# A hybrid decoder layer on eight cores: joining the stages in front of the gates, and how the down weights are cast

**Trace summary.** One profiled execution on the slowest core, in us unless ns is written; L12 is line 12 of the kernel. 1 busy time (PEld: TensorE's weight loads), 2 busy tenths in 40 slices (PEclk: granted clock), 3 DMA queues, 4 the chain that ended last, 5 costly groups with the idle time before them and its releaser, 6 DMA issues.

```text
span 3638.7 us, 42919 instructions; the slowest of 8 cores (3569.7 to 3638.7 us)
## 1 busy us (share of the span) xinstructions
PE 2802.5 (77%) x14602; PEld 1385.6 (38%) x14864; DVE 1111.7 (31%) x1498; ACT 848.0 (23%) x1703; POOL 635.0 (17%) x716
## 2 busy tenths in 40 slices
PE   3999996695557999999968995774478988888840
PEld 2344442342223444444434553442234443444410
DVE  5211103324553111111124553453223322323227
ACT  5000004445553111111104332341011211111100
POOL 0000000002222121111200010001223433333310
PEclk9999998896667999999979997996789999999975
DMA  8999999999999999999996558416897699898999
GB/s 226 110 113 119 116 118 114 112 126 110 110 112 120 127 140 133 122 127 122 127 206 148 130 120 77 87 48 81 216 290 237 216 270 312 239 256 241 271 312 311
DMA packets 105000, 597.80 MB, mean 164 GB/s; under 512 B 31815, under 2 KB 48327, under 8 KB 75600
## 3 DMA queue, kind: packets, MB, share of 16 engines
q0 software_dynamic: 71264, 482.51, 75.6%
q1 hardware_dynamic: 33536, 112.54, 11.5%
HBM read 1023.25 MB, written 251.41 MB: 350 GB/s over the span
## 4 chain that ended last, share of the span: by engine, by line
PE 58%; DMA 23%; DVE 7%; issue 6%; ACT 5%; another core or an unknown queue 1%; DVEq 0%; POOL 0%; SPq 0%; ACTq 0%; POOLq 0%
DMA s_wgu<-wguB,s_widx 11%; PE p_psC L481 6%; PE p_psG L936 6%; PE p_psG L931 6%; PE p_PM L1178 4%; PE p_psGt L1879 4%; PE p_psUp L1879 4%; PE p_psQ L662 3%; ACT s_P L815 3%; PE p_psA L467 3%; PE p_psYa L944 3%; PE p_psYc L941 3%; PE p_psB L472 3%; DMA s_yyH<-ysS 3%; DMA s_wdn<-wdnB,s_widx 2%
## 5 line engine op out<-in xcount | busy, mean ns | idle before, releaser
L1879 PE MATMUL p_psGt<-s_wgu,s_XeT 128*128 x986 | 263.7, 424 | 130.9 <-DMA s_wgu<-wguB,s_widx 123.3
L936 PE MATMUL p_psG<-s_xnT,s_wr 128*128 128x512 bf16 x1002 | 231.4, 381 | 9.1 <-DMA s_wr<-w_ring 8.0
L1894 PE MATMUL p_psY<-s_wdn,s_actT 128*128 x966 | 224.0, 381 | 17.1 <-DMA s_wdn<-wdnB,s_widx 15.1
L1178 PE MATMUL p_PM<-s_wmix,s_mgt 128*128 128x512 bf16 x994 | 232.5, 386 | 4.8 <-issue 2.5
L931 PE MATMUL p_psG<-s_xnT,s_wr 128*128 128x512 bf16 x1000 | 231.2, 381 | 3.2 <-DVEq L94 2.0
L1879 PE MATMUL p_psUp<-s_wgu,s_XeT 128*128 x988 | 226.8, 379 | 1.1
L481 PE MATMUL p_psC<-s_u,s_diag 128*128 128x512 bf16 x968 | 214.5, 378 | 16.1 <-DVE s_u L511 14.8
L1962 DVE TENSOR_TENSOR s_hact<-p_psUp,s_sg 128x512 bf16<-128x512 f32 x63 | 43.6, 691 | 579.0 <-PE p_psUp L1879 579.0
L1879 PEld LDWEIGHTS p_psGt<-s_wgu,s_XeT 128*128 128x128 bf16 x1008 | 106.3, 107 | 264.3 <-issue 182.8
L976 DVE TENSOR_TENSOR s_s<-p_psYc,s_s 128x512 f32<-128x512 f32 x64 | 44.2, 691 | 521.0 <-PE p_psYc L941 521.0
L238 POOL DMA_DIRECT2D wguB<-w_gu x128 | 64.7, 510 | 620.3 <-PE p_PM L1264 191.4
(11 more groups left out here) (284 smaller groups left out, 4100.4 us busy)
## 6 DMA issues: line engine op xcount, KB each, us to landing
wguB<-w_gu POOLq DMA_DIRECT2D x128, 1024.0 KB, 38.5
s_wr<-w_ring POOLq DMA_DIRECT2D x82, 512.0 KB, 24.3
wdnB<-w_dnA POOLq DMA_DIRECT2D x32, 1024.0 KB, 38.7
s_xtA<-x SPq DMA_DIRECT2D x16, 1024.0 KB, 8.3
s_hD<-x SPq DMA_DIRECT2D x16, 1024.0 KB, 5.9
h2S<-s_hD SPq DMA_DIRECT2D x16, 1024.0 KB, 7.7
s_yyH<-ysS POOLq DMA_DIRECT2D x16, 1024.0 KB, 28.4
s_htH<-h2S SPq DMA_DIRECT2D x12, 1024.0 KB, 16.3
```

The source lines that it names most:

```text
L936: m = pe.matmul(psG1[nb][:], wg1[:, kc, :], xnT[:, kc, ns], start=(kc == 0), stop=(kc == KC - 1))
L1178: m = pe.matmul(out[:], mgt[t % NG3][:, kc, :], wmix[cg][:, kc, :], start=(kc == 0), stop=(kc == KC - 1))
L1879: m = pe.matmul(ps[:], XeT[i % 2][:, kc, :], wgu8[:, bass.ds(off + 2 * (kc * 2 * DE + o), 2 * DE)].bitcast(BF16), start=(kc == 0), stop=(k ...
L1894: m = pe.matmul(psY[n % 3][:], actT[i % 2][:, fc, :], wdn8[:, bass.ds(off + 2 * (fc * D + cg * 512), 1024)].bitcast(BF16), start=(fc == 0) ...
```

**Old kernel.**

- time, median of 3 runs: 3680.2 us (3659.46 to 3683.06)
- profiled execution, slowest core: span 3638.7 us; the record gives no time of its own for it, and it lies apart from the three timed runs
- spans of the 8 cores: 3569.7 to 3638.7 us, granted clock 0.890 to 0.900
- TensorE busy: 2802.5 us, 77%
- VectorE, ScalarE, GpSimd busy: 1111.7, 848.0, 635.0 us
- DMA, GpSimd's queue: 482.51 MB, 75.6% of the 16 engines
- DMA, the hardware queue: 112.54 MB, 11.5%
- stage C, 1142 to 1826 us: 684 us: TensorE busy 665.95, DMA share 0.97
- stage M, 1826 to 1925 us: 99 us: TensorE busy 59.69, DMA share 1.01
- map of stage G, 2541 to 2605 us: 64 us: TensorE busy 20.04, DMA share 0.70
- stage H, 3500 to 3638 us: 138 us: TensorE busy 0, DMA share 0.98

**Reference program.**

```python
def conformer_conv(a, b, dw_w, dw_b, ln_g, ln_b, w_out):
    u = a * jax.nn.sigmoid(b)
    u = lax.conv_general_dilated(
        u, dw_w.astype(u.dtype), window_strides=(1,), padding=[(CONV_WIDTH - 1, 0)],
        dimension_numbers=('NWC', 'WIO', 'NWC'), feature_group_count=CONV_CH) + dw_b
    u = jax.nn.silu(layer_norm(u, ln_g, ln_b))
    return u @ w_out
...
# sliding_window_gqa: 16 query heads of 64 on 2 key/value heads, rms norm of q and k,
# blocks of 128 queries against 256 keys, bias, window of 128, sinks in the softmax
    s = s * (HEAD_DIM ** -0.5) + bias
    s = jnp.where(valid[None, :, None, None], s, NEG)
    m = jnp.maximum(s.max(axis=-1, keepdims=True), sink)
    p = jnp.exp(s - m)
    p = p / (p.sum(axis=-1, keepdims=True) + jnp.exp(sink - m))
    o = jnp.einsum('bnkgqs,bnskd->bnqkgd', p.astype(vb.dtype), vb)
...
# reference
        xn = rms_norm(h, norm_mix_g[l])
        proj = xn @ w_in[l]
        ca, cb, q, k, v, gl = jnp.split(proj, splits, axis=-1)
        y_conv = conformer_conv(ca, cb, ...)
        y_attn = sliding_window_gqa(q, k, v, ...) @ w_attn_out[l]
        g = jax.nn.sigmoid(gl.reshape(B, T, N_BRANCHES, D))
        merged = g[:, :, 0] * y_conv + g[:, :, 1] * y_attn
        h = h + merged @ w_mix_out[l]
        h = h + memory_cross_attention(...)
        h = h + hierarchical_moe(...)      # per expert: (silu(x @ w_g) * (x @ w_u)) @ w_down
```

**Modification.** The front joins stage A with the projections of q, k and v, block of 512 tokens by block. The attention core and the convolution become one stage: the convolution's matmuls are cut into 256 steps of at most 8 matmuls, and after each step comes a piece of attention (a score, a transposition or a product with v). The convolution's result goes to DRAM as float32 (`convS`), while GpSimd adds its sums and sums of squares over the chunks; the gate stage loads it again, and normalises it there. The sigmoids there and in the convolution become tanh(x/2), with factors of 0.5 folded in elsewhere. Of the down weights a quarter, not a half, is cast in DRAM; the rest is gathered as float32 and cast on the way. The gate and up weights are cast and gathered in two halves, and the order of casts changes: 59 pieces before the gate stage (101 before), 48 in it (48), 53 in stage D (11). The diff, cut to its core:

```diff
-HDN = 2 * D
+HDN = D
+HGU = KC * DE
...
-CH_CONV, CH_V, CH_K, CH_Q, CH_C, CH_M, N_CH = 0, 16, 17, 18, 26, 74, 82
+CH_V, CH_K, CH_Q, CH_CONV, CH_C, CH_M, N_CH = 0, 1, 2, 10, 26, 74, 82
...
+        self.wguB = [self.dscratch("wguB%d" % s, [NE * 128, HGU], BF16) for s in range(2)]
...
+        self.convS = self.dscratch("convS", [8, 4, 128, 512], F32)
...
-            self.stage_a(es)
-            self.stage_conv(es)
-            self.stage_conv_norm()
-            self.stage_attn_proj(es)
-            self.stage_attn_core()
+            self.stage_front(es)
+            self.stage_attn_conv()
             self.att_es.close()
-            self.stage_c()
+            self.stage_gate()
...
+            if RING <= i < CH_CONV:
+                self.pool.dma_start(out=self.wextra[i - RING][:].rearrange("p k c -> p (k c)"),
+                                    in_=self.I['w_ring'][i]).then_inc(self.extra_loaded[i - RING], 16)
+                continue
...
+                r0, s = ex * 128 + 64 * (m % 2), m // 2
+                pool.dma_start(out=self.wguB[s][r0:r0 + 64, :].rearrange("a (b c) -> a b c", c=2048),
+                               in_=I['w_gu'][r0:r0 + 64, s * HGU:(s + 1) * HGU].rearrange("a (b c) -> a b c", c=2048)).then_inc(self.s_wB[ex // 8], 16)
...
+            self.ring_to(CH_CONV)
+            pool.dma_start(out=bias[:].rearrange("p a h c k -> p (a h c k)"), in_=I['biasQ']).then_inc(self.bias_loaded, 16)
+            for k in range(PRE_FRONT):
+                self.precast(1, qkv_proj, 14 + 3 * k)
+            self.ring_to(CH_CONV + RING)
...
+        def act_norm(tt):
+            b = tt % 2
+            act.wait_ge(x_loaded[tt % NB], 16 * (tt // NB + 1))
+            if tt >= 2:
+                act.wait_ge(transposed, 2 * (tt - 1))
+                act.wait_ge(scaled_dve, tt - 1)
+            act.activation(out=xs[b][:], in_=xt[tt % NB][:], func=AF.Square, accum_out=ssq[b][:]).then_inc(stat, 1)
+            act.wait_ge(stat, 3 * tt + 1)
+            act.activation(out=rstd[b][:], in_=ssq[b][:], func=AF.Ln, bias=self.epsc, scale=1.0 / D).then_inc(stat, 1)
+            act.wait_ge(stat, 3 * tt + 2)
+            act.activation(out=rstd[b][:], in_=rstd[b][:], func=AF.Exp, scale=-0.5).then_inc(stat, 1)
+            act.wait_ge(stat, 3 * tt + 3)
+            act.activation(out=xs[b][:, 0:HALF], in_=xt[tt % NB][:, 0:HALF], func=AF.Copy, scale=rstd[b][:]).then_inc(scaled_act, 1)
...
+            for tt in range(4):
+                pe_xT(tt)
+            for n in range(4):
+                pe_v(n)
+                if n > 0:
+                    pe_sum(NP * n - 1)
+                for m in range(NP):
+                    pe_qk(n, m)
+                    if m > 0:
+                        pe_sum(NP * n + m - 1)
+                    if m % 2 == 1 and n < 3:
+                        pe_xT(4 * (n + 1) + m // 2)
+            pe_sum(4 * NP - 1)
...
-    def stage_conv(self, es):
+    def stage_attn_conv(self):
...
+        psA = self.ps(les, "psA", [128, 512])
+        psB = self.ps(les, "psB", [128, 512])
+        psC = self.ps(les, "psC", [128, 512])
+        psS = self.pss(les, "psSc", 2, [128, 2, 256])
         psT = self.pss(les, "psT", 2, [128, 4, 128])
-        psO = self.ps(les, "psO", [128, 8, 128])
...
+        steps = [(c, n, s) for c in range(9) for n in range(4) for s in range(8) if (c < 8 or s >= 4) and (c > 0 or s < 4)]
...
+        def attn_at(g):
+            j, k = divmod(g, 16)
+            out = []
+            if k % 2 == 0 and j < NT:
+                out.append(('score', j, k // 2))
+            if k % 2 == 1:
+                f = (k - 11) // 2 % 8
+                jj = j if k >= 11 else j - 1
+                if 0 <= jj < NT:
+                    out.append(('trans', jj, f))
+            if k in (4, 12) and j > 0:
+                out.append(('pv', j - 1, k // 12))
+            return out
...
+        def pe_conv(c, n, s):
+            ns = slice(n * 512, (n + 1) * 512)
+            if s < 4:
+                i = 4 * c + n
+                if s == 0 and i > 0:
+                    pe.wait_ge(u_done, i)
+                if s == 2 and i > 0:
+                    pe.wait_ge(gated, i)
+                w = self.ring_wait(CH_CONV + 2 * c + s // 2) if n == 0 and s % 2 == 0 else self.wr[(CH_CONV + 2 * c + s // 2) % RING]
+                ps = psA if s < 2 else psB
+                for kc in range(8 * (s % 2), 8 * (s % 2) + 8):
+                    m = pe.matmul(ps[:], w[:, kc, :], xnT[:, kc, ns], start=(kc == 0), stop=(kc == KC - 1))
+                if s % 2 == 1:
+                    m.then_inc(proj_a if s < 2 else proj_b, 1)
+                return
+            ch, p = c - 1, s - 4
+            i = 4 * ch + n
+            if n == 0:
+                pe.wait_ge(diag_done, 4 * ch + p + 1)
+                if p == 0:
+                    pe.wait_ge(u_done, 4 * (ch + 1))
+            if p == 0 and i > 0:
+                pe.wait_ge(evicted, i)
+            for k in range(8 * p, min(8 * p + 8, CW)):
+                m = pe.matmul(psC[:], diag[:, k, :], u[ch % 2][:, n * 512 + k:n * 512 + k + 512], start=(k == 0), stop=(k == CW - 1))
+            if p == 3:
+                m.then_inc(taps, 1)
         def pe_prog():
             pe.wait_ge(self.bias_loaded, 16)
...
+            for g in range(G_END):
+                if g < len(steps):
+                    pe_conv(*steps[g])
+                for kind, j, q in attn_at(g):
+                    if kind == 'score':
+                        pe_score(j, q)
+                    elif kind == 'trans':
+                        pe_trans(j, q)
+                    else:
+                        pe_pv(j, q)
...
+        def act_conv(ch, n):
+            i = 4 * ch + n
+            act.wait_ge(taps, i + 1)
+            if i >= NCV:
+                act.wait_ge(summed, 2 * (i - NCV) + 1)
+                act.wait_ge(conv_stored[i % NCV], 16 * (i // NCV))
+            act.activation(out=cv[i % NCV][:], in_=psC[:], func=AF.Identity, bias=self.pc('dwb', ch)).then_inc(evicted, 1)
+            act.wait_ge(evicted, i + 1)
+            if i >= 2:
+                act.wait_ge(summed, 2 * (i - 2) + 2)
+            act.activation(out=sq[i % 2][:], in_=cv[i % NCV][:], func=AF.Square).then_inc(squared, 1)
...
+        def pool_sum(ch, n):
+            i = 4 * ch + n
+            pool.wait_ge(evicted, i + 1)
+            if ch > 0:
+                pool.wait_ge(summed, 2 * (i - 4) + 1)
+            pool.tensor_tensor(out=sums[:, 0, n, :], in0=sums[:, 0, n, :], in1=cv[i % NCV][:], op=ALU.add).then_inc(summed, 1)
+            pool.wait_ge(squared, i + 1)
+            if ch > 0:
+                pool.wait_ge(summed, 2 * (i - 4) + 2)
+            pool.tensor_tensor(out=sums[:, 1, n, :], in0=sums[:, 1, n, :], in1=sq[i % 2][:], op=ALU.add).then_inc(summed, 1)
...
+            for g in range(G_END):
+                if g < len(steps):
+                    c, n, s = steps[g]
+                    if s == 7:
+                        pool_sum(c - 1, n)
+                    if s == 3 and n == 3:
+                        self.ring_to(CH_CONV + 2 * c + RING + 2)
+                    if g % 16 in (1, 6, 11) or g in (45, 93, 141, 189, 237):
+                        self.precast(1)
+                if g > 0 and g % 8 == 0 and g <= 16 * NT:
...
+            for i in range(32):
+                sp.wait_ge(evicted, i + 1)
+                sp.dma_start(out=self.convS[i // 4, i % 4], in_=cv[i % NCV][:]).then_inc(conv_stored[i % NCV], 16)
...
+        def pool_centre(n):
+            for c in range(8):
+                k = 8 * n + c
+                if c == 0:
+                    pool.wait_ge(n_mean, 2 * n + 2)
+                pool.wait_ge(cl_loaded[k % NL], 16 * (k // NL + 1))
+                pool.tensor_tensor(out=cl[k % NL][:], in0=cl[k % NL][:], in1=sums[:, 0, n, :], op=ALU.subtract).then_inc(centred, 1)
...
+        def pe_sums(n):
+            if n > 0:
+                pe.wait_ge(n_mean, 2 * n)
+                pe.wait_ge(n_var, n)
+            pe.matmul(psYc[0][:], self.ones_f[:], sums[:, 0, n, :], start=True, stop=True)
+            pe.matmul(psYc[1][:], self.ones_f[:], sums[:, 1, n, :], start=True, stop=True).then_inc(s_sum, 1)
...
+        def dve_scale(n):
+            dve.wait_ge(n_rstd, n + 1)
+            for c in range(8):
+                k = 8 * n + c
+                dve.wait_ge(centred, k + 1)
+                dve.tensor_tensor(out=cl[k % NL][:], in0=cl[k % NL][:], in1=sums[:, 1, n, :], op=ALU.mult).then_inc(scaled, 1)
...
-                self.precast(1 if i < NT - 2 else N_CASTS, m_full, done('o', i, 0))
+                self.precast((3 if i < 11 else 2) if i < NT - 2 else N_CASTS, m_full, done('o', i, 0))
...
-        def load_gu(i):
+        def load_gu(i, half):
             s = i % NSL
-            pool.indirect_dma_start(out=wgu[:, s * LGU:(s + 1) * LGU], out_offset=None, in_=self.wguB[:, :],
```

(178 more changed lines are left out.)

856 lines of the change are left out of this document (349 added, 507 removed).

**Effect.** Run time went down by 3.0%.

The changed kernel takes 3567.4 us (median of 4 runs, 3547.5 to 3577.8) against 3681.6 us of the kernel before in the same comparison: a ratio of 0.970, with a 95% interval from 0.965 to 0.975. It is faster by 3.0%, where 6.9% was forecast, and lies above the forecast range. The profiled executions differ by 62 us only, where the timed medians differ by 114: the slowest core's span went from 3638.7 to 3576.7 us. The profile of the kernel before is of an execution faster than its timed ones, and that of the changed kernel is of the longest of its four (3577.8 us).

The account below looks back on a forecast made before the run. The prediction took TensorE to bound the joined stage and DMA to be nearly full in stage D: 3680 - 317 - 20 + 20 + 35 + 10 = 3408 us, put at 3425 us for nearly full DMA queues, between 3345 and 3520 us.

Parts of the forecast that it names:

- Attention and convolution in one stage, bound by TensorE, 565 us: Joined stage: TensorE always has matmuls during the softmax chain; about 565 us in place of 882, 317 us less.
- the front ahead of it 240 us: Before the joined stage: x and the projections overlap, about 240 us in place of 260, 20 less.
- Gate stage +20 us: Gate stage (684 us): it starts by reloading the convolution and normalising it with GpSimd, 20 us more.
- Stage D and the start of the experts +35 us: Stage D takes 53 casts instead of 11, its DMA becomes nearly full, the expert stage starts late: 35 us more.
- Experts +10 us: Expert stage: float32 gather of down weights adds DMA time, halved gate/up loads shorten waits; together 10 us more.
- The strongest way to no gain: Joined stage's in-order queues wait on each other, 850 us; D and experts grow 100 us: 3730 us; no own chance.

**Why the prediction was wrong.**

The main cause of the 3.0%, where 6.9% was forecast, is that the front became about 290 us shorter and stage D with the wait for the first expert about 190 to 217 us longer, by the profiles. 43 casts of expert weights, hidden behind the old front, now run in stage D, where they slow the transfers that each tile needs and stand ahead of the first expert's. With nothing but these 43 casts moved, the kernel before went from 3679.8 to 3886.3 us (ratio 1.060); with all 53 casts of stage D cut to one row each, the changed kernel went from a ratio of 0.972 to 0.921. The front's gain was real, and most of it was given back.

Point by point:

- **Attention and convolution in one stage, bound by TensorE, 565 us; the front ahead of it 240 us.** The cause was right: TensorE was busy 569 of 597 us at a granted clock of 0.98, where attention alone had been granted 0.65. That the sum came out, 800 us against 805 forecast, is in part luck: the joined stage took 32 us more than forecast and the front, at 203 us, 37 us less.
- **Gate stage +20 us.** Undersized: 740 in place of 684 us, +56. TensorE waited 28.6 us for the normalised convolution at its start, and its clock from 819 to 1001 us was granted at 0.72 and then 0.87.
- **Stage D and the start of the experts +35 us.** This is the step that failed: the direction and the cause, more casts in a DMA that fills up, were right, and the size was not: +190 us by the stretches of the slowest cores, +217 us on the median core, from stage D's first matmul with the cross attention's query weights to the first expert's matmul. The prediction gives no working for its 35. Its own rows give nearly that number: in stage D and the map the DMA was busy 0.53 x 616 + 0.70 x 64 = 371 us and idle for 309 us, and the 37.5 whole pieces that are added, at the 9.3 us of the attention stage, are 349 us, 40 us over the room. (There are 43 more pieces, as the kernel before had 10 there and not 11, and 11 of the 53 are half pieces.) So what failed is the reckoning itself, that idle DMA time can be filled to the last and that a piece has one price. The DMA's busy time grew to 0.96 x 870 = 835 us, by 464 and not by 349, and 35 us stayed idle: 40 + 115 + 35 = 190 us. In the packet records of the slowest cores the casts of stage D took 498 us of the 16 engines, 10.5 us for a whole piece, and the ten of the kernel before 63 us, 6.3 each. Most packets were no slower than in the joined stage (medians 2.40 and 2.39 us for 16 KB), but 68 of them took over 8 us, 56 us of the 16 engines in all, and none had there. Why is open.
- **Where the loss shows.** 14 of the 53 pieces leave in one burst at tile 14, ahead of the routing table's scatters and the first expert's weights in the same queue, and the wait to the first expert grew from 56 to 192 us. With these 14 left out it was 82 us. Yet spreading them over the tiles gained only some 20 to 30 us in this stretch, since the tiles then grew from about 650 to 766 us: the burst is the place where the loss shows, and not its size.
- **Experts +10 us.** Nearly right, +14 to +20 us on the median core, from the first expert's matmul to the last, as the sum of two opposite effects that both were larger: the halved loads gave probably about 32 us, and the float32 gather of the down weights took about 50 us. The latter buys back about as much ahead of the experts, so the two ways of casting give totals that can't be told apart.
- **The strongest way to no gain** was put as in-order queues that wait for each other in the joined stage, with 100 us of DMA behind it. The first half did not happen. The second did, with about double the size. Its sum does not come out either: with 850 us for the joined stage and 100 us behind, the forecast's terms give 3748 us and not 3730, and the parts named add up to 882 us.

A reading that no run tested, but that the pages allow: the kernel moves about 1274 MB to and from memory on each core, before and after, and did so at 350 GB/s over its whole span before the change. The highest rate of any run here is 365 GB/s, of the kernel with half of the down weights cast in DRAM. The forecast 3425 us would have needed 372 GB/s. So what the casts ran out of may be the memory and not the DMA engines; a shorter front with the same bytes then has little to gain.

The Trainium skill, page "DMA: Bandwidth & Descriptors", section "Issuing engines are not separate DMA queues", says that transfers started by GpSimd, SyncE or ScalarE end up on the same 16 DMA engines and interleave. The runs agree: with the casts spread over the tiles in GpSimd's queue, a 1 MB store from SyncE's own queue took 66.4 us to land, and 7.7 us in the kernel before.

**What to carry to other kernels.**

Before shortening a stage that TensorE bounds, ask what else was using its time. Background DMA of a fixed size needs a ledger over the whole kernel: busy time of the DMA engines to be moved, against their idle time (length times one minus the share) in the stage that takes it over, and the difference is added to the end. That is the least that it costs. Here the ledger gives 349 - 309 = 40 us, and the stretch grew by 190 to 217 us, since not all idle time could be used, small transfers waited behind the casts, and a cast's price was not fixed: 6.3 us of 16 engines one at a time, 9.3 us in a row, 10.5 us beside other work. Then compare the bytes: if the page's memory traffic over the whole span is near the highest that any kernel here reached, shortening one stage moves the traffic and does not remove it. In a queue that is served in order, bulk work must not be put ahead of the small transfers on which the next stage starts; but if the engines are full, a better order moves the wait more than it removes it.

**What the runs showed of the hardware.**

- A full DMA queue behind a stage need not cost it anything: the attention stage took 297 us with the DMA share at 0.98 and at 0.00, and the joined stage took 597 us at a share of 0.90, and at 0.96 with half of the down weights cast in DRAM.
- A cast piece has no fixed price. In the attention stage 32 pieces of 1 MB kept 16 DMA engines busy for 297 us at 110 GB/s, with 4.7 us for a 32 KB packet (median); the ten pieces that the kernel before issued one by one in stage D took 2.5 us for such a packet. The profile counts 1 MB a piece, but a piece reads 2 MB of float32 and writes 1 MB of bfloat16, so 110 GB/s are, by estimate, 330 GB/s of memory traffic, beside the page's 350 GB/s over the whole span. Whether the cast or the memory sets the price in the attention stage was not tested.
- Some packets are held up for long: in stage D and the wait behind it of the changed kernel 129 packets took over 8 us, 110 us of the 16 engines in all, and 83 in the kernel before (74 us); in the attention stage before and in the joined stage there was none.
- Two queues share a DMA engine by packets, not by bytes. With the casts spread, between 1720 and 1800 us of one core the packet records show 446 cast packets, at 2.4 us each, beside 516 packets of SyncE's queue, at 0.35 us each. That is nearly one to one, so the short packets got about a seventh of the time. The Trainium skill, page "DMA: Bandwidth & Descriptors", section "Queues, rings and completion order", states that each engine goes round its queues a packet at a time; the counts fit this, if one record is one such packet.
- Cutting attention into pieces between other matmuls kept TensorE's granted clock at 0.98 (2.4 GHz nearly all the time), where attention alone was granted 0.65 (0.67 with no casts beside it).
